# In outputs by channels, every second k tile takes its narrow matmul ahead of its wide one

**Profiler page.** How to read it: one execution, slowest core, us unless ns; L and a number is a source line. 1 busy time by engine, 2 the same in 40 slices (tenths; PEclk the granted TensorE clock), 3 DMA queues, 4 the chain that set the end, 5 groups by cost and what they waited for, 6 DMA issues and landing times.

```text
span 2772.1 us, 35237 instructions
## 1 busy us (share of the span) xinstructions
PE 2704.6 (98%) x13836; PEld 2287.8 (83%) x13836; DVE 1914.6 (69%) x2599; ACT 1368.1 (49%) x1983; POOL 19.1 (1%) x39
## 2 busy tenths in 40 slices
PE   5999999999999999999999999999999999999998
PEld 3788888888888788888888888888878888888886
DVE  7778677788897665554555477678577757765775
ACT  2267676655544643444434465554455434443443
POOL 0000000000000000000000000000000000000000
PEclk9999999999999999999999999999999999999999
DMA  9954656789887576555555555443545555555553
GB/s 370 384 215 160 209 196 233 251 323 349 314 291 268 203 265 233 192 190 190 191 190 190 193 181 183 175 144 130 190 173 184 195 193 189 183 190 194 183 191 132
DMA packets 161132, 596.55 MB, mean 215 GB/s; under 512 B 18087, under 2 KB 18248, under 8 KB 159624
## 3 DMA queue, kind: packets, MB, share of 16 engines
q1 hardware_dynamic: 156632, 571.51, 58.7%
q0 software_dynamic: 4336, 22.81, 2.2%
HBM read 590.05 MB, written 4.19 MB: 214 GB/s over the span
## 4 chain that ended last, share of the span: by engine, by line
PE 89%; DVE 5%; ACT 2%; DMA 1%; issue 1%; SPq 0%; POOL 0%; DVEq 0%; ACTq 0%
PE PS L656 88%; DVE WL L1897 2%; DVE ACC L1900 1%; ACT WH L1261 1%; DMA W<-in_ada 1%; DVE G L1897 1%; DMA W<-in_w_lru_out 0%; DVE G L1900 0%; PE PS L1042 0%; PE PS L865 0%; ACT L1490 0%; DVE TT L1897 0%; ACT TT L1517 0%; DVE G L1903 0%; DMA W<-in_w_in 0%
## 5 line engine op out<-in xcount | busy, mean ns | idle before, releaser
L1897 DVE TENSOR_TENSOR WL<-W,WH 128x1024 fp32r<-128x1024 f32 x889 | 1080.7, 1223 | 666.8 <-ACT WH L1261 665.8
L1261 ACT ACTIVATE WH<-W 128x1024 fp32r<-128x1024 f32 x889 | 933.1, 1056 | 691.5 <-PE PS L656 650.1
L656 PE MATMUL PS<-XA,WH 128*128 128x512 f32 (+1 forms) x3136 | 1104.1, 398 | 8.3 <-DVE WL L1897 5.3
L656 PE MATMUL PS<-XA,WL 128*128 128x256 f32 x3096 | 866.0, 280 | 0.0
L656 PEld LDWEIGHTS PS<-XA,WH 128*128 128x128 f32 x3136 | 586.9, 188 | 146.6 <-DVE WL L1897 7.4
L656 PE MATMUL PS<-WH,XA 128*128 128x512 f32 (+1 forms) x2048 | 635.7, 390 | 6.4 <-DVE XA L1897 6.4
L656 PEld LDWEIGHTS PS<-XA,WL 128*128 128x128 f32 x3096 | 585.7, 189 | 1.8 <-issue 0.7
L656 PEld LDWEIGHTS PS<-WH,XA 128*128 128x128 f32 x2048 | 384.6, 188 | 86.0 <-DVE XA L1897 8.0
L656 PE MATMUL PS<-WH,XB 128*128 128x512 f32 x1440 | 447.6, 390 | 0.6 <-DVE G L1897 0.6
L656 PE MATMUL PS<-WL,XA 128*128 128x512 f32 (+1 forms) x1024 | 397.5, 388 | 0.0
L656 PEld LDWEIGHTS PS<-WH,XB 128*128 128x128 f32 x1440 | 270.4, 188 | 56.8 <-DVE G L1897 0.9
(11 more groups left out here) (222 smaller groups left out, 1473.1 us busy)
## 6 DMA issues: line engine op xcount, KB each, us to landing
W<-in_w_in SPq DMA_DIRECT2D x209, 512.0 KB, 4.6
W<-in_ada SPq DMA_DIRECT2D x192, 512.0 KB, 6.1
W<-in_w_ffn_in SPq DMA_DIRECT2D x176, 512.0 KB, 4.1
W<-in_w_up SPq DMA_DIRECT2D x176, 512.0 KB, 4.2
W<-in_w_ffn_out SPq DMA_DIRECT2D x88, 512.0 KB, 3.7
W<-in_w_down SPq DMA_DIRECT2D x88, 512.0 KB, 4.4
W<-in_w_lru_out SPq DMA_DIRECT2D x32, 512.0 KB, 5.3
W<-in_w_attn_out SPq DMA_DIRECT2D x32, 512.0 KB, 5.7
```

The costliest lines, as they stand in the source:

```text
L656: return e.matmul(o, l, r, start=start, stop=stop, skip_group_check=True)
L1261: return e.activation(o, a, ACT.Copy)
L1897: return e.tensor_tensor(o, a, b, op)
```

**Old kernel.**

| what | value |
|---|---|
| time, median of 3 runs | 2768.58 us (2766.73 to 2772.14) |
| profiled execution: its time, its span | 2774.05 us, 2772.1 us |
| PE busy, share of the span | 2704.6 us, 98% |
| PEld busy | 2287.8 us, 83% |
| DVE busy | 1914.6 us, 69% |
| ACT busy | 1368.1 us, 49% |
| chain that ended last: PE at L656 | 88% of the span |
| mean granted TensorE clock | 0.996 of full speed |

**Task.**

```python
proj = h @ w_in[l] + b_in[l]                              # first block
merged = gate_lru * (y_lru @ w_lru_out[l]) + gate_attn * (y_attn @ w_attn_out[l])
gate, up = jnp.split(h2 @ w_ffn_in[l], 2, axis=-1)
...
proj = xn @ w_in[l]                                       # second block
gu = hn @ w_up[l]
f = (jax.nn.gelu(g, approximate=True) * u) @ w_down[l]
```

**Modification.** The change passes a flag to `pair`, which then issues the narrow matmul first and the wide one second. In `gemm` the flag is set on every odd k tile; in the part of `group` that takes one k tile after another it is set for every second output; in its last part, which takes two k tiles of each output in turn, it is set for the second of them. The weights, columns and banks of the matmuls, their number and the waits stay, and so does the matmul count before each signal.

```diff
-        def pair(b, X, kt, first, last, key):
-            whi, wlo, names = columns(P)
+        def pair(b, X, kt, whi, wlo, first=False, last=False, narrow_first=False):
+
+            if narrow_first:
+                mul(b[:, S:2 * S], wlo, X[kt][:, 0:S], False, False)
+                return mul(b, whi, X[kt], False, last)
             mul(b, whi, X[kt], first, False)
-            m = mul(b[:, S:2 * S], wlo, X[kt][:, 0:S], False, last)
...
+            return mul(b[:, S:2 * S], wlo, X[kt][:, 0:S], False, last)
...
-                pair(bank_of(key), X, kt, j == 0, j == len(kts) - 1, key)
+                whi, wlo, names = columns(P)
+                last = j == len(kts) - 1
+                m = pair(bank_of(key), X, kt, whi, wlo, j == 0, last, j % 2 == 1)
...
-                    pair(bank_of(key), X, kt, False, False, key)
+                    whi, wlo, names = columns(P)
+                    m = pair(bank_of(key), X, kt, whi, wlo, narrow_first=keys.index(key) % 2 == 1)
...
-                b, last = bank_of(key), kt == KT - 1
-                mul(b, whi, X[kt], False, False)
-                m = mul(b[:, S:2 * S], wlo, X[kt][:, 0:S], False, last)
+                last = kt == KT - 1
+                m = pair(bank_of(key), X, kt, whi, wlo, False, last, last)
```

More of the change, by code:

```diff
@@ L699, in columns @@
             return WH[:, u % USLOTS, c:c + n], WL[:, u % USLOTS, c:c + n], ends
-        def pair(b, X, kt, first, last, key):
-            whi, wlo, names = columns(P)
+        def pair(b, X, kt, whi, wlo, first=False, last=False, narrow_first=False):
+            if narrow_first:
+                mul(b[:, S:2 * S], wlo, X[kt][:, 0:S], False, False)
+                return mul(b, whi, X[kt], False, last)
             mul(b, whi, X[kt], first, False)
-            m = mul(b[:, S:2 * S], wlo, X[kt][:, 0:S], False, last)
-            names += [key] if last else []
-            if names:
-                m.then_inc(*mm(*names))
+            return mul(b[:, S:2 * S], wlo, X[kt][:, 0:S], False, last)
         def free_bank(key):
@@ L721, in gemm @@
                     w.wait_ge(*xl[ready, kt])
-                pair(bank_of(key), X, kt, j == 0, j == len(kts) - 1, key)
+                whi, wlo, names = columns(P)
+                last = j == len(kts) - 1
+                m = pair(bank_of(key), X, kt, whi, wlo, j == 0, last, j % 2 == 1)
+                names += [key] if last else []
+                if names:
+                    m.then_inc(*mm(*names))
         def three(key, X, kt, tb, whi, wlo, first, last):
```

**Outcome.** The kernel needs nearly the same time, 0.26% less.

| what | before | after |
|---|---|---|
| time, median of 9 runs each | 2768.99 us (2765.81 to 2772.14) | 2761.93 us (2760.04 to 2766.55) |
| ratio to before, 95% interval | | 0.9974 (0.9964 to 0.9983) |
| profiled execution: its time, its span | 2774.05 us, 2772.1 us | 2761.3 us, 2759.4 us |
| PE busy | 2704.6 us | 2690.6 us |
| PEld busy | 2287.8 us | 2277.3 us |

The kernel became faster by 7.1 us, 0.26%. The two profiled executions differ by more, 12.7 us; the one of before (2774.05 us) was slower than all nine of the median.

A forecast was written before the change was run, and what follows sets the result against it. TensorE, busy 98% of the span, was taken as the bound. Saving 8 ns on each of about 1,700 couples gives 13 to 14 us, less waits 11 to 12, hence 2757 us, between 2752 and 2770 eight times in ten.

The forecast's parts named there:

- TensorE bounds the kernel where the change acts: TensorE is busy 98% of the span, and its matmuls at L656 are 88% of the chain that ended last.
- Narrow to narrow is no dearer than narrow to wide: Between two 256-column matmuls in a row the step should be 0.12 us, against 0.118 us for narrow to wide.
- Wide to wide falls to 0.227 us, the step in outputs by tokens: Two wide matmuls in a row step by 0.227 us, as by tokens, where wide to narrow takes 0.235 us.
- Two tiles cost 0.706 us before: Four alternating wide and narrow steps sum to 0.706 us; the new order takes 0.698 us, 8 ns less.
- About 1,700 couples, less the stretches that wait for weights: Couples outside the ramps save 13 to 14 us; waits near 340 to 440 and 560 to 620 us leave 11 to 12.
- a weight load that a narrow matmul is too short to hide: Rival: two narrow in a row expose two loads, the second 5 ns dearer, 2776 us, or nothing changes; chance of slower 0.10.

**Why the prediction was right, and where not.**

The forecast was 2757 us, 11.6 us below the 2768.6 us known then, as a gain of 8 ns for every two tiles; measured were 2761.9 us beside 2769.0, a gain of 7.1 us (0.26%, interval 0.17 to 0.36%). A pair below is the wide and the narrow matmul of one tile, a couple two such pairs, and a block 12 pairs in a row with nothing between them.

The main cause of the measured gain is a pace, not a cheaper transition. With wide and narrow matmuls strictly alternating, an undisturbed stretch ran at exactly 346.7 or exactly 353.3 ns a pair, chosen at a break (a wait, a few transposes or sums) and kept to the next; in the profiled execution of before four fifths of the blocks were slow (179 of 225), among them all of the last 745 us, which took 6.5 us more than after the change. In the changed order all blocks ran at 348.1 to 349.4 ns. What shows it best: with the old order left as it was, and six short matmuls added, with which two of the three long late stretches changed to the fast pace (the third was fast by a wait), the kernel took 2763.0 us beside 2770.3 us, ratio 0.9976 (0.9967 to 0.9986), a gain of the same size as the change's 0.9974.

- **TensorE bounds the kernel where the change acts.** This held: PE busy fell by 14.0 us, and the profiled spans by 12.7 us.
- **Narrow to narrow is no dearer than narrow to wide.** This held: 115 ns from start to start after the change, 116 ns for narrow to wide.
- **Wide to wide falls to 0.227 us, the step in outputs by tokens.** This step failed. Between the wide matmuls of a couple the step is 233 ns on average, like the 233 to 236 ns of wide to narrow; the lowest of 1,675 was 229. The saving that was put on this one transition is spread over all four (703.9 ns for two tiles before, 696.9 after, mean of the blocks), and it is an average over two different things: 10 ns gained for two tiles where the old pace was slow, 3.3 ns lost where it was fast.
- **Two tiles cost 0.706 us before.** This was read from a slow stretch and taken for all. At 629 to 674 us the same pairs ran at 346.7 ns, already below the new pace. Even the place that was read, at 700 us, ran at 346.7 ns in the traces of two other kernels, the ones with short matmuls added near the end, whose instructions up to there are the same. So the 8 ns for two tiles were 7.0 on average in the one profiled execution, which was slower than all nine timed ones, and less where more stretches are fast.
- **About 1,700 couples, less the stretches that wait for weights.** The stretches that wait gave nothing, as said: 87.7 us before and 87.6 after for the same 500 matmuls from 323 us on. But undisturbed couples are fewer than counted: the blocks hold 2,700 pairs, 1,350 couples, and 1,350 times 7.0 ns is 9.5 us. The median gain is 7.1 us; the late 745 us alone show 6.5 us in the traces. The difference fits the early stretches: their blocks, ahead of 2026 us, have a mean of 350.7 ns in the trace of before but 348.2 and 348.8 in the two other traces with the same instructions, and 348.6 after the change, so that in such an execution the change gains next to nothing there. That the forecast came near the time is therefore partly luck: the gain came from a pace that it did not know.
- **The other side: a weight load that a narrow matmul is too short to hide.** With the narrow matmul lengthened from 256 to 320 columns, which gives a load 27 ns more, the penalty of 6.7 ns stayed (380 ns a pair over a floor of 373.3). So the slow pace is not that. With narrow first in every tile, so that the order within a tile changed but wide and narrow still alternated, the time stayed at 1.0005 of before (0.9995 to 1.0014). The gain needs equal matmuls side by side, and not too many of them: in another run, with four wide and four narrow in a row a pair took 350.7 ns and the time was 0.9995 of before (0.9986 to 1.0004).

What stays open is what inside TensorE makes the slow pace, and why couples have one pace of 348.3 ns while fours have 350.7. The runs show that it is a state that is set at a break and kept, not which resource TensorE waits for. Nor do they show what decides it at a break, where the same instructions went one way in one execution and the other way in another.

**What to carry to other kernels.**

Before pricing a reordering from one place of the trace, take the pace of the same instruction pattern in several stretches, and of the same stretch in more than one execution: two exact values with nothing between them mean that a state is being averaged, and a gain can lie in leaving the state rather than in the new order. Such a state can be tested cheaply by one short added instruction at a break; compare then from the added instruction on, as the stretches ahead of it can differ by themselves (here by 7.6 us). Long undisturbed stretches deserve that look first, since a bad start is paid for until their end.

**What the runs showed of the hardware.**

- At a granted clock of 1.00 (2.4 GHz) the steps of these float32r matmuls, each with a weight load of its own, are 226.7 ns for 512 columns by tokens and 120 ns for 256 columns one after another: in both cases the columns divided by 2.4 GHz and 13.3 ns more. The fast pace of 346.7 ns is the sum of the two. The Trainium skill, "TensorE: Matmul & The Clock Gate", section "Wait — 56ns, not 53.3ns?", puts the addition at about 2.5 ns for a warm matmul, in an example in bf16; the trace does not agree for this stream, and the measurement decides.
- The same stream of alternating 512- and 256-column matmuls has two steady paces, 346.7 and 353.3 ns a pair. Which one a stretch takes is not fixed by the instructions: the 303 matmuls from about 680 us on ran at 353.3 ns in one trace and at 346.7 in two others. With 512 and 320 columns only the slow kind was seen, 380 ns over a floor of 373.3.
- One added matmul of 288 columns turned the slow pace into the fast one five times of five, and the fast one into the slow the one time that it met it; one of 276 or 296 columns turned the fast into the slow three times of three each. With one of 288 and one of 272 columns ahead of it, a stretch then kept the fast pace for 960 matmuls, until its end.
